# The first norm of a transformer pair, by token tile, with its high and low parts straight from PSUM

## What was changed

x comes in two loads, one a token tile, and each tile is squared, rooted and scaled by itself. The first weight piece is issued right behind x; the small parameter rows move from SP's queue to ScalarE's. ScalarE makes the high parts of the normed rows from PSUM, with the gain as its scale, and VectorE the low parts from PSUM; hT, which the gate columns read, is evacuated behind them. The gate columns stand behind units 0 and 1, and their fold behind unit 2. The chains of all phases on an engine share a semaphore.

```diff
@@ sync
-            sp.dma_start(x[:, :, :], A["x"][0].rearrange("(t p) d -> p t d", p=P)).then_inc(sem("x_in"), 16)
-            for name, n in (("norm1_g", 8), ("norm2_g", 8), ("head_norm_g", 4), ("pool_scale", 4)):
-                sp.dma_start(prow1[...], ...)
-            sp.dma_start(prow1[24:56, :], A["conv_w"]...)
+            for t in range(NT):
+                sp.dma_start(x[:, t, :], A["x"][0, t * P:(t + 1) * P, :]).then_inc(sem("x_in%d" % t), 16)
+            ring.load(sp, Q_, piece(Q_), w_in[:, 0:512].rearrange("(c p) n -> p c n", p=P))
             sp.wait_ge(sem("wg_zeroed"), 1)
...
-            for j, c0 in enumerate(IN_COLS):
+            for j, c0 in list(enumerate(IN_COLS))[1:]:
                 ring.load(sp, Q_ + j, piece(Q_ + j), w_in[:, c0:c0 + 512].rearrange("(c p) n -> p c n", p=P))
@@ scalar
+            for name, n in (("norm1_g", 8), ("norm2_g", 8), ("head_norm_g", 4), ("pool_scale", 4)):
+                act.dma_start(prow1[...], ...)
+            act.dma_start(prow1[24:56, :], A["conv_w"]...)
             act.wait_ge(sem("consts"), 1)
             k.prepare(act)
-            act.wait_ge(sem("x_in"), 16)
-            k.squares(act, "n1", 0, hT[:, :, :].rearrange("p (t c) n -> p t (c n)", t=NT))
-            k.root(act, "n1", 0)
-            for j in range(4):
-                if j == 3:
-                    splits.ahead(act, "high", 1)
-                banks.moved(act, ("n1", j))
-                splits.made("high", ("hT", j), act.copy(hTh[:, 2 * j:2 * j + 2, :], hT[:, 2 * j:2 * j + 2, :]))
+            for t in range(NT):
+                act.wait_ge(sem("x_in%d" % t), 16)
+                act.activation(hT[:, 4 * t:4 * t + 4, :].rearrange("p c n -> p (c n)"), x[:, t, :], ACT.Square,
+                               accum_out=k.stat[:, t:t + 1]).then_inc(sem("norm_squares"), 1)
+                act.wait_ge(sem("norm_mean"), k.nth("n1") + t)
+                act.activation(k.stat[:, t:t + 1], k.stat[:, t:t + 1], ACT.Sqrt).then_inc(sem("norm_root"), 1)
+            banks.moved(act, "prm1")
+            for c in range(KC):
+                if c == 4:
+                    splits.ahead(act, "high", 1)
+                bank = banks.take(act, ("n1", c // 2))
+                act.activation(hTh[:, c, :], bank[:, c % 2 * S:(c % 2 + 1) * S], ACT.Copy, scale=prm1[:, c:c + 1])\
+                    .then_inc(sem("n1_high"), 1)
+            splits.ahead(act, "high", 4)
             bank = banks.take(act, "gr")
             banks.release(act.copy(part_sums[:, :], bank[:, 0:S]), "gr")
-            splits.ahead(act, "high", 4)
-            chain = Chain(act, sem("actA"))
+            splits.ahead(act, "high", 5)
+            chain = Chain.after(act, sem, "act", env["counted"])
             act.wait_ge(sem("fx"), 1)
             chain(act.activation(rows[:, AB, :], rows[:, FX, :], ACT.Abs))
             chain(act.activation(rows[:, E, :], rows[:, AB, :], ACT.Exp, scale=-1.0))
-            splits.ahead(act, "high", 5)
+            splits.ahead(act, "high", 6)
@@ vector
-            k.scale(v, chain, "n1", 0, EPS1)
-            bank = banks.take(v, "prm1")
-            last = v.tensor_copy(prm1[:, 0:56], bank[:, 0:56])
-            banks.release(last, "prm1")
+            for t in range(NT):
+                c, r = k.stat[:, t:t + 1], k.stat[:, 2 + t:3 + t]
+                v.wait_ge(sem("norm_squares"), t + 1)
+                v.tensor_scalar(c, c, 1.0 / D, EPS1, ALU.mult, ALU.add).then_inc(sem("norm_mean"), 1)
+                v.wait_ge(sem("norm_root"), k.nth("n1") + t)
+                chain(v.reciprocal(r, c))
+                v.tensor_scalar(xn[:, t, :], x[:, t, :], r, None, ALU.mult).then_inc(sem("norm_scaled"), 1)
+                if t == 0:
+                    ...
             banks.moved(v, "prm1")
+            for c in range(KC):
+                bank = banks.take(v, ("n1", c // 2))
+                v.wait_ge(sem("n1_high"), c // 2 * 2 + 2)
+                v.scalar_tensor_tensor(hTl[:, c, :], bank[:, c % 2 * S:(c % 2 + 1) * S], prm1[:, c:c + 1],
+                                       hTh[:, c, :].bitcast(F32), ALU.mult, ALU.subtract).then_inc(sem("n1_low"), 1)
+            splits.ahead(v, "low0", 2)
             k.evacuate(v, banks, "n1", prm1[:, 0:8])
-            for j in range(4):
-                splits.wait(v, "high", ("hT", j))
-                splits.made("low0", ("hT", j), v.tensor_tensor(hTl[:, 2 * j:2 * j + 2, :], hT[:, 2 * j:2 * j + 2, :],
-                                                              hTh[:, 2 * j:2 * j + 2, :].bitcast(F32), ALU.subtract))
-            splits.ahead(v, "low0", 2)
+            splits.ahead(v, "low0", 3)
+            conv(0)
+            splits.ahead(v, "low0", 4)
             v.wait_ge(sem("gb_in"), 32)
             bank = banks.take(v, "gates")
             v.tensor_scalar(rows[:, FX, :], bank[0:4, S:2 * S], gb[:, 1:2], None, ALU.add).then_inc(sem("fx"), 1)
-            splits.ahead(v, "low0", 4)
-            conv(0)
             splits.ahead(v, "low0", 6)
@@ tensor
-            k.transposes(pe, banks, "n1")
-            pe.wait_ge(sem("wg_in"), 16)
-            few_columns("gr", wg, "n1")
+            for t in range(NT):
+                k.row_transposes(pe, banks, "n1", t)
...
-            feature_major(0, ("qk", 0), gates)
-            for j in range(1, 4):
+            feature_major(0, ("qk", 0))
+            pe.wait_ge(sem("wg_in"), 16)
+            few_columns("gr", wg, "n1")
+            feature_major(2, ("qk", 1), gates)
+            for j in range(2, 4):
                 feature_major(2 * j, ("qk", j))
```

More of the change, by code:

```diff
@@ L300, in wait, with after @@
         self.eng.wait_ge(self.sem, self.n)
+    @classmethod
+    def after(cls, eng, sem, name, counted):
+        chain = counted[name] = cls(eng, sem(name), counted[name].n if name in counted else 0)
+        return chain
 def keep_busy(pe, bank, ones, n):
@@ L316, in build @@
     sems = {}
+    counted = {}
     def sem(name):
@@ L414, in nth @@
     def nth(tag):
-        return {"n1": 1, "n2": 2, "nm": 4, "nf": 5, "nn": 6, "fin": 8}[tag]
+        return {"n1": 1, "n2": 3, "nm": 5, "nf": 6, "nn": 7, "fin": 9}[tag]
     @staticmethod
@@ L770, in _ @@
         def _(act):
+            for name, n in (("norm1_g", 8), ("norm2_g", 8), ("head_norm_g", 4), ("pool_scale", 4)):
+                act.dma_start(prow1[P1[name]:P1[name] + n, :],
+                              A[name][0].rearrange("(c p) -> c p", p=P)).then_inc(sem("prow1_in"), 16)
+            act.dma_start(prow1[24:56, :], A["conv_w"][0].rearrange("i (c p) -> (i c) p", p=P))\
+                .then_inc(sem("prow1_in"), 16)
             act.wait_ge(sem("consts"), 1)
             k.prepare(act)
-            act.wait_ge(sem("x_in"), 16)
-            k.squares(act, "n1", 0, hT[:, :, :].rearrange("p (t c) n -> p t (c n)", t=NT))
-            k.root(act, "n1", 0)
-            for j in range(4):
-                if j == 3:
+            for t in range(NT):
[7 more added lines that the diff above has]
+                if c == 4:
                     splits.ahead(act, "high", 1)
-                banks.moved(act, ("n1", j))
-                splits.made("high", ("hT", j), act.copy(hTh[:, 2 * j:2 * j + 2, :], hT[:, 2 * j:2 * j + 2, :]))
+                bank = banks.take(act, ("n1", c // 2))
+                act.activation(hTh[:, c, :], bank[:, c % 2 * S:(c % 2 + 1) * S], ACT.Copy, scale=prm1[:, c:c + 1])\
+                    .then_inc(sem("n1_high"), 1)
+            splits.ahead(act, "high", 4)
             bank = banks.take(act, "gr")
             banks.release(act.copy(part_sums[:, :], bank[:, 0:S]), "gr")
-            splits.ahead(act, "high", 4)
-            chain = Chain(act, sem("actA"))
+            splits.ahead(act, "high", 5)
+            chain = Chain.after(act, sem, "act", env["counted"])
             act.wait_ge(sem("fx"), 1)
@@ L853, in _ @@
         def _(g):
-            chain = Chain(g, sem("poolA"))
+            chain = Chain.after(g, sem, "pool", env["counted"])
             g.memset(ones[:, :], 1.0).then_inc(sem("ones_set"), 1)
@@ L899, in _ @@
         def _(v):
-            chain = Chain(v, sem("dveA"))
+            chain = Chain.after(v, sem, "dve", env["counted"])
             def conv(j):
@@ L922, in _ @@
                 .then_inc(sem("fold"), 1)
-            k.scale(v, chain, "n1", 0, EPS1)
-            bank = banks.take(v, "prm1")
-            last = v.tensor_copy(prm1[:, 0:56], bank[:, 0:56])
-            banks.release(last, "prm1")
-            banks.moved(v, "prm1")
-            k.evacuate(v, banks, "n1", prm1[:, 0:8])
-            for j in range(4):
-                splits.wait(v, "high", ("hT", j))
-                splits.made("low0", ("hT", j), v.tensor_tensor(hTl[:, 2 * j:2 * j + 2, :], hT[:, 2 * j:2 * j + 2, :],
-                                                              hTh[:, 2 * j:2 * j + 2, :].bitcast(F32), ALU.subtract))
-            splits.ahead(v, "low0", 2)
+            for t in range(NT):
```

(29 more changed lines are left out.)

## The program it belongs to

```python
def rmsnorm(x, g):
    y = x * lax.rsqrt(jnp.mean(x * x, axis=-1, keepdims=True) + EPS)
    return y * g

def hybrid_mixer(h, w_in, ...):
    p = h @ w_in                                   # 1024 x 2568
    qk = silu(causal_depthwise_conv(p[..., :2 * W], conv_w))
    v, o = p[..., 2 * W:3 * W], p[..., 3 * W:4 * W]
    gates = p[..., 4 * W:4 * W + 2 * H]            # 8 columns: input and forget gates
    u = p[..., 4 * W + 2 * H:]
    ...                                            # mLSTM over q, k, v, gates; pooling of u
    return concatenate([y_m, y_p]) @ w_out

def first_block(x, ...):
    x = x + hybrid_mixer(rmsnorm(x, norm1_g), ...)
    x = x + moe_ffn(rmsnorm(x, norm2_g), ...)      # 32 experts, top 4
    return rmsnorm(x, normf_g)

def reference(x, ...):
    x = first_block(x, ...)
    return second_block(x, ...)                    # attention, delta rule, conv FFN
```

## Baseline

| what | value |
| --- | --- |
| median of 3 runs | 1642.42 us (1639.07 to 1646.04) |
| the profiled execution | 1638.97 us, span 1636.9 us |
| TensorE busy | 1613.6 us (99% of the span) |
| VectorE, ScalarE, GpSimd busy | 624.3, 469.2, 279.0 us |
| transfers | 507.65 MB, mean 310 GB/s |
| transfers in the experts' stretch, slices 5 to 25 of 40 | 425 to 428 GB/s |
| granted TensorE clock | 1.00 in each stretch from 0 to 40 us, 0.79 from 40 to 45, 0.87 from 45 to 50 |

### Profiler output for the unedited kernel

One profiled execution on the slowest core, in us unless ns is written; L12 is line 12 of the kernel. 1 busy time (PEld: TensorE's weight loads), 2 busy tenths in 40 slices (PEclk: granted clock), 3 DMA queues, 4 the chain that ended last, 5 costly groups with the idle time before them and its releaser, 6 DMA issues. The chain is left out here.

```text
span 1636.9 us, 22580 instructions
## 1 busy us (share of the span) xinstructions
PE 1613.6 (99%) x9168; PEld 926.8 (57%) x9168; DVE 624.3 (38%) x1168; ACT 469.2 (29%) x699; POOL 279.0 (17%) x171
## 2 busy tenths in 40 slices
PE   9999999999999999999999999999999999999998
PEld 8853333333333333333333333688798799999986
DVE  7743211211121211212121211575585444468852
ACT  5421011111111110111111110475555554454443
POOL 3500000000000000000000000345133324445552
PEclk9999999999999999999999999999999999999999
DMA  9598999999999999999999999543124215546542
GB/s 347 206 368 337 428 428 425 427 428 426 427 428 426 427 428 428 426 428 428 428 427 428 428 428 428 195 153 141 68 104 155 103 52 197 178 163 197 174 187 103
DMA packets 92918, 507.65 MB, mean 310 GB/s; under 512 B 8987, under 2 KB 32584, under 8 KB 68264
## 3 DMA queue, kind: packets, MB, share of 16 engines
q1 hardware_dynamic: 92696, 506.00, 76.4%
q10 hardware_dynamic: 144, 0.52, 0.1%
HBM read 505.46 MB, written 1.05 MB: 309 GB/s over the span
## 5 line engine op out<-in xcount | busy, mean ns | idle before, releaser
L186 POOL TENSOR_TENSOR low<-ring,high 128x1024 fp32r<-128x1024 f32 x81 | 201.3, 2486 | 1302.2 <-ACT high L183 1302.1
L1596 PE MATMUL ps<-ring,x 128*64 128x512 f32 x1536 | 337.5, 594 | 1.6 <-DMA ring<-in_w_up 1.6
L1596 PEld LDWEIGHTS ps<-ring,x 128*64 128x64 f32 x1536 | 108.0, 137 | 227.3 <-issue 222.4
L183 ACT CAST high<-ring 128x1024 fp32r<-128x1024 f32 x162 | 168.2, 1047 | 202.0 <-PE ps L1732 123.8
L1725 PE MATMUL ps<-hTh,high 128*128 128x256 f32 x800 | 200.1, 286 | 2.4 <-DVE hTl L633 1.9
L1726 PE MATMUL ps<-hTl,high 128*128 128x256 f32 x800 | 199.0, 285 | 0.0
L1629 PE MATMUL ps<-ring,x 128*64 128x512 f32 x752 | 171.7, 598 | 0.0
L186 DVE TENSOR_TENSOR low<-ring,high 128x1024 fp32r<-128x1024 f32 x81 | 114.5, 1413 | 147.7 <-ACT high L183 147.6
L1725 PEld LDWEIGHTS ps<-hTh,high 128*128 128x128 f32 x800 | 154.9, 194 | 4.2 <-issue 3.8
L1726 PEld LDWEIGHTS ps<-hTl,high 128*128 128x128 f32 x800 | 155.1, 194 | 0.0
L1469 DVE TENSOR_SCALAR hT<-ps 128x512 f32<-128x512 f32 x32 | 22.1, 692 | 295.8 <-PE ps L1596 295.8
(11 more groups left out here) (481 smaller groups left out, 2116.4 us busy)
## 6 DMA issues: line engine op xcount, KB each, us to landing
ring<-in_w_down SPq DMA_DIRECT2D x52, 2048.0 KB, 20.2
ring<-in_w_gate SPq DMA_DIRECT2D x48, 2048.0 KB, 17.9
ring<-in_w_up SPq DMA_DIRECT2D x48, 2048.0 KB, 18.3
ring<-in_w_in SPq DMA_DIRECT2D x23, 2048.0 KB, 8.8
extra<-in_w_gate SPq DMA_DIRECT2D x16, 2048.0 KB, 18.8
extra<-in_w_up SPq DMA_DIRECT2D x16, 2048.0 KB, 17.4
extra<-in_w_down SPq DMA_DIRECT2D x14, 2048.0 KB, 20.8
ring<-in_w_up SPq DMA_DIRECT2D x22, 1024.0 KB, 6.8
```

The costliest lines, as they stand in the source:

```text
L183: eng.copy(hi, self.raw(u)).then_inc(self.sem("high_split"), 1)
L186: eng.tensor_tensor(lo, self.raw(u), hi.bitcast(F32), ALU.subtract).then_inc(self.sem(who + "_split"), 1)
L1596: last = pe.matmul(bank[h * CAP:(h + 1) * CAP, :], xg[:, c, kh, :], w[:, c, h * 512:(h + 1) * 512], start=False, stop=kh == 1 and c == 3)
```

## Expected

The start was taken as bound by loading, norming, turning and splitting x before the first weight unit. A 1.5 us gain against 2.04 us of gate columns, plus a 1 us stall, gave about 1.5 us slower: 1644 us, 1638 to 1649.

## Measured

Change in run time: +0.43%.

The changed kernel takes 1647.89 us (median of 20 runs, 1644.88 to 1650.75) where the kernel before takes 1640.77 us (20 runs, the three ahead of the prediction among them, 1637.81 to 1646.04): a ratio of 1.0043, 95% interval 1.0037 to 1.005. It is slower by 7.1 us.

A forecast was written before the change was run, and what follows sets the result against it.

The forecast's parts named there:

- I allow 1 us for that stall: At unit 7: ScalarE's high part, issued behind the gate row chain, may come after TensorE wants it; 1 us allowed.
- The delay of the row chain: Gate row operations that ended at 32.70 us: to end some 3 to 5 us later, as the gates come two units later.
- a separate and unlikely way to 1652 us: TensorE's longer idle before unit 0 and at unit 7 lowers its clock over several units; slower by over 0.5%: chance 0.05.
- unit 0 to end 1.5 us earlier: Kernel start: one row scaling fewer and no detour of normed rows through SBUF let unit 0 end 1.5 us earlier.
- VectorE's 4.97 us by 3.6: Before unit 0: 2.48 us evacuation and 2.49 us subtraction give way to eight operations from PSUM, about 0.45 us each.
- 2.04 us were counted for them: Gate columns, before in the shadow of the splitting, would add 2.04 us to TensorE's path between units 1 and 2.
- 0.5 was reckoned: Net loss of 0.5 us from the earlier end of unit 0 and the gate columns' new place, before the stall.
- a delay of the mixer passes undiminished through the experts: Experts' transfers run at 425 to 428 GB/s once the mixer's buffers come free, so its shift passes to the end.

## Looking back

### Why the prediction was right in the bound and wrong in the sum

The prediction was slower by about 1.5 us, 1644 us, within half a per cent of the time before, range 1638 to 1649. Measured: 7.1 us slower, 1647.89 us, 0.43% (interval 0.37 to 0.50%). The direction and the range held; the size came out nearly five times as large. That the range held is in part luck: it was reckoned from 1642.42 us, the median of three runs, and 7.1 us on top of that lie outside it (1649.5). Over 20 runs the kernel before measured 1640.77 us.

**The main cause.** The gate columns, placed behind units 0 and 1 with their fold behind unit 2, start VectorE's chain of gate rows at 27.79 us instead of 19.82, and its last needed row ends at 37.63 us instead of 32.70. ScalarE's program has the exponential of that row ahead of the high part of unit 7, so that cast starts at 39.93 us instead of 34.99. TensorE wants unit 7 at about 38.5 us and idles for 2.44 us. Two runs isolate it. With only the gate columns and the order of work around them moved in the kernel before, the wait is 2.44 us again and the time 7.3 us longer. With the changed kernel's gates left late, but the two parts of unit 7 put ahead of the gate chain, the wait is gone and the time is 1641.94 us, about 1.5 us over the kernel before (0 to 3.1): 5 to 6 of the 7.1 us hang on that late cast. A third run shows that it suffices for most of the loss: in the kernel before, with two copies and a root on ScalarE ahead of that cast whose results nothing reads, TensorE waited 2.40 us and the kernel took 5.4 us longer (3.4 to 7.5).

**The step that failed most: "I allow 1 us for that stall".** The mechanism was named: the chain of gate rows ends later, and the high part of unit 7, queued behind it on ScalarE, may come after TensorE wants it. The delay of the row chain was right (3 to 5 us predicted, 4.93 measured). The price of the stall was too low in two ways. The wait itself is 2.44 us: before, the cast had ended about 0.9 us ahead of need and TensorE arrives 1.6 us later now, so of 4.94 us some 2.4 are left. And the wait can cost more than itself: in the changed kernel the granted clock fell behind it, and two sets of unit 7 took 1.72 and 1.91 us instead of 1.1, so the unit took 1.5 us longer. In the kernel before with only that cast held up it took 1.6 us longer; with only the gate columns moved, 0.1 us. The prediction kept the clock as a separate and unlikely way to 1652 us; the runs give it a part in the usual case. With TensorE given 2.3 us of products that nothing reads in the wait, unit 7 ran at the full clock and unit 10 started 2.9 us earlier than in the changed kernel, though the whole time of that run was not separated from the changed kernel's.

**The front: "unit 0 to end 1.5 us earlier" was wrong.** The third set of unit 0 starts at 17.44 us instead of 17.53. The first tile was normed by 7.16 us, but TensorE's program turns it only behind the parameter rows (8.30 us) and three products of ones, at 9.89 us. Then ScalarE makes the high part of unit 0 (1.06 us) in the middle of the eight high parts of the rows, which take 3.16 us, and VectorE's low parts wait for them: the last ends at 16.25 us, where the detour through SBUF ended at 16.34. The sum had replaced VectorE's 4.97 us by 3.6 and had not followed the chain through ScalarE. TensorE also idles longer in front of unit 0 now (2.00 us instead of 0.37), because the gate columns no longer stand there. The second and third sets of unit 0 took 1.91 and 1.64 us (1.11 and 1.22 before) at a granted clock of 0.50 between 16 and 18 us, and what follows unit 0 starts 0.2 us later than before (18.91 instead of 18.68 us). With only the gate columns moved it was the same: 2.34 us idle, and a third set of 2.07 us. The prediction counted the gate columns as a cost at their new place, not as work that had filled a gap at their old one.

**The gate columns themselves: mis-sized the other way.** 2.04 us were counted for them between units 1 and 2, the measured row of before; but there they were paced by the evacuation that feeds them. Back to back they take 1.07 us. So by unit 6 the loss is 1.5 us where 0.5 was reckoned (2.04 less 1.5): the gain in front that did not come outweighs the cheaper columns.

**That a delay of the mixer passes undiminished through the experts: right within what one execution shows.** The shift of 5.64 us at unit 10 was 7.52 us behind the experts, with 1.9 us added at the first expert by a lower clock (0.64 and 0.79 for six microseconds). The run with only the gate columns moved had 4.75 and 4.65 us, without that fall.

**What stays open.** How the 7.1 us divide between waiting and clock is known only roughly. Over its 20 runs the changed kernel has a mean granted clock of 0.9933; 27 further runs of the kernel before have 0.9958. One less the clock, times the span, is 11.1 and 6.9 us, so I estimate that at most some 4 us of the loss are lower clock and the rest waiting. Slow products in unit 7 are 1.5 us of these 4; where the rest falls is not shown. With only the cast of unit 7 held up the same reckoning gives 3.6 us more than in the kernel before. The stretch behind the experts, with the same work in all kernels, took 595.8 to 599.9 us in the profiled executions (597.0 before), so the starts of single executions and the medians of the time agree only to about 3 us.

### What to carry to other kernels

Work that moves off an early place to a later one is to be followed through every program that waits for its result, down to whatever stands behind that wait in program order: here the victim was not the gates, but the unrelated cast of unit 7, queued behind them on ScalarE. When such a cast has under a microsecond of slack, put it ahead of the wait; that alone brought back most of the loss. Look also at what the moved work leaves behind at its old place: here an idle gap of TensorE in front of unit 0. And price such a gap at its length at least: in two of three executions with a wait of 2.4 us at unit 7, slow products in that unit cost another 1.5 to 1.6 us.

### What the runs showed of the hardware that was not expected

The subtraction of 128x1024 elements that VectorE does in 1.22 us took 2.38 us at 25.48 us in the changed kernel, while GpSimd ran the same operation from 24.40 to 26.78 us; a scan of 4x256 elements took 2.25 us beside GpSimd, and one at 33.72 us 0.68 us without:

```profile
34.25 2.39 POOL L266 TENSOR_TENSOR low_first<-ring,high_first 128x1024 fp32r<-128x1024 f32 x1 [7.47 <-ACT high_first L263]
...
34.94 2.25 DVE L974 TENSOR_TENSOR_SCAN extra<-extra 4x256 f32<-4x256 f32 x1
```

Each ends roughly as if it had begun when GpSimd ended. The gate rows stand behind that subtraction and start at 27.79 us, 0.85 us after TensorE's fold of the gates had ended (25.91 us and 1.03 of work). That is about a third of the wait at unit 7, by the order of the rows alone; no run took the collision out. The kernel before has such a collision too: the row operation at 30.26 us took 2.44 us beside GpSimd, where the same operation takes 0.41 us in the changed kernel. The Trainium skill ("SBUF — State Buffer", Who interferes with whom) says that a VectorE instruction with two inputs in SBUF contends with a GpSimd instruction that reads SBUF; the rows here agree.

The same idleness does not always bring the same clock. TensorE idles 1.33 us ahead of the first expert in both kernels. From the windows view (window, length, busy time of TensorE, its weight loads, VectorE, ScalarE and GpSimd, granted clock, DMA share, GB/s), the changed kernel:

```profile
134.00:137.00 3.00, 1.67 (x12) 0.62 (x12) 0.72 (x8) 1.10 (x2) 0.00 (x0) 1.00 0.22 81
137.00:140.00 3.00, 3.00 (x14) 0.73 (x8) 2.77 (x11) 0.77 (x1) 0.00 (x0) 0.64 0.27 100
```

and the kernel before, at the same place of its program:

```profile
128.00:131.00 3.00, 1.67 (x10) 0.59 (x6) 0.77 (x9) 0.73 (x2) 0.00 (x0) 1.00 0.18 46
131.00:134.00 3.00, 3.00 (x20) 0.96 (x20) 2.64 (x9) 1.14 (x1) 0.00 (x0) 1.00 0.40 145
```

TensorE is busy 1.67 us of three in both; the clock falls to 0.64 in one and stays at 1.00 in the other. The 64 products behind that gap took 15.65 us in the changed kernel and in the run with unit 7's parts put ahead of the gate chain, and 13.95 us in the four other executions. Over the 20 runs of the changed kernel the time goes with the mean granted clock: 1644.88 us at 0.995, 1650.75 us at 0.991.
